# Attention probabilities turned by way of memory and VectorE's block transposes instead of TensorE's

## The chip, the cores and the metric

One core of a Trainium2 chip runs the whole kernel. The metric is the device time of one execution in microseconds; lower is better. TensorE multiplies matrices into the banks of PSUM, VectorE and ScalarE do the elementwise work, GpSimd ("POOL") some of it, and SyncE ("SP") issues the transfers between the chip's memory and SBUF.

## The reference, cut to what matters

One layer on x of 2048 x 1024 in float32: a token mixer with two head groups, then a mixture of experts. The change touches the second head group, a sliding-window attention with 8 query heads, 2 key heads, head width 64, chunks of 64 and a window of two chunks:

```python
s = jnp.einsum('bnigrd,bnjgd->bngrij', qc, kb) * (d ** -0.5)
s = s - slopes[:, :, None, None] * dist
s = jnp.where(valid[None, :, None, None, None, :], s, -jnp.inf)
sink = jnp.broadcast_to(sinks.reshape(1, 1, Hkv, R, 1, 1), s.shape[:-1] + (1,))
p = jax.nn.softmax(jnp.concatenate([s, sink], axis=-1), axis=-1)[..., :-1]
o = jnp.einsum('bngrij,bnjgd->bnigrd', p.astype(v.dtype), vb)
```

## The kernel before

The mixer runs in steps 0 to 17 over 16 tiles of 128 rows; five engines each run their own program, and only semaphores tie them. Steps 2 to 15 are a loop over pairs of steps. In step i the projections of tile i are made (qk, v, g, kv, qb), and what is left of tile i-1 (gated linear attention, window attention, output projection) and of tile i-2 (router) is finished. TensorE's order in a step is that of the list JOBS: qk, att, dS, v, router, pT, g, og, ob, kv, la, qb, xT, wo, s, keT. The jobs take the eight PSUM banks in turn, and a job first waits until the last user of its bank has been copied out (bank_free).

The softmax of a tile of 128 queries: the four s jobs at the end of step i-1 make the scores (L500). VectorE adds the slopes (L849) and takes the maximum; ScalarE takes the exponentials (L610). At the start of step i, VectorE multiplies with the reciprocal of the sum (L705): the part for the 64 keys of the chunk before the tile goes to pp, a view of the gate tile g_t, and the part for the tile's own 128 keys stays in sc. The product with the values contracts over keys, so keys must lie on partitions: TensorE turns p with twelve 128x128 transposes (L317: pTp from g_t, pTc0 and pTc1 from sc), ScalarE copies each bank into pTp and pTc (L533), and the ob job multiplies (L449 the tile's own keys, L458 the chunk before).

Around it in TensorE's order: the router job of step i (L407) multiplies u2T in two halves of the array; ScalarE copies both halves into the tile halves (L527, L528) and a small product on TensorE sums them (L418). That product stands behind the pT jobs and ahead of g:

```python
        if runs(INDEX["router"], i):
            wait(pe, sem("halves_ready"), i - 1)
            pe.matmul(bk["router"][:, P:P + NR], halves[0:100, :], C["twice"][0:100, :], start=True, stop=True)\
                .then_inc(sem("router_summed"), 1)
```

Step 16 has no projections any more but still has the pT jobs and a router; step 17 has a router and no pT.

Two tiles already go through memory: mixA (the result of the gated attention) is stored by four transfers into a permuted place (L267), loaded as mixQ (L269), and VectorE's transpose of 32x32 blocks (L806) makes mixT of it; h is stored and loaded back in quarters for the router (L272, L277) and turned by L726. The transfers of the mixer are all issued by SP in program order: loads of x and xT for the next tile (L250, L253), store of v2 (L256), load of x for h (L261), the mixA path, store of h and its quarters.

VectorE's order around the change: p (L705), keys (L712), qk bias (L714), turn of u2T (L726), h scaled (L684), causal mask (L735), states (L742, L749), v bias (L760), diagonal (L668), logits (L767), g bias (L777), gated output (L784).

Of the kernel before, what the change touches and what calls it, by code (L numbers as in the profile page):

```python
# [24 lines left out]
P = 128  # L25
# [27 lines left out]
SPARE = 2 * P  # L53
WIDTHS = (P, P + TAIL // 2, MAIN)
# [63 lines left out]
def mixer(nc, sem, bank, A, C, scratch, ctx):  # L118


    def sb(name, shape, dt=F32):
        return ctx.enter_context(nc.sbuf_tensor(name, shape, dt))
# [34 lines left out]
    g_t = sb("g_t", [P, VA])  # L157
    E = sb("decays", [P, 3, QKA])
    dec = sb("dec", [P, 4])
    keT = sb("keT", [P, QKA])  # L160
# [15 lines left out]
    pTp = sb("pTp", [P, 4, P])  # L176
    pTc = sb("pTc", [P, HB, P])
# [67 lines left out]
    def sp_iter(sp, i, par):  # L245

        if not isinstance(i, int) or 1 <= i < NT - 1:
            wait_apart(sp, rider, (sem("ss1_ready"), i + 1))
            nxt = i + 1 if isinstance(i, int) else (i + 1) & (NT - 1)
            sp.dma_start(x[:, :], tile_rows(A["x"], nxt)).then_inc(sem("x_loaded"), 16)  # L250
            wait_apart(sp, rider, (sem("uT_ready"), 2 * i + 2))
            src = A["x_t"][nxt] if isinstance(nxt, int) else A["x_t"][bass.ds(nxt, 1)].rearrange("o p k q -> p (o k) q")
            sp.dma_start(xT[:, :, :], src).then_inc(sem("xT_loaded"), 16)  # L253
        if not isinstance(i, int) or i >= 2:
            wait_apart(sp, rider, (sem("v2_ready"), i - 1))
            sp.dma_start(tile_rows(scratch["v2"], i - 2), h[:, par, :]).then_inc(sem("v2_stored"), 16)  # L256
        if not isinstance(i, int) or i < NT:
            if isinstance(i, int) and i == 1:
                clear_spare(sp)
            wait_apart(sp, rider, (sem("v2_stored"), 16 * (i - 1)))  # L260
            sp.dma_start(h[:, par, :], tile_rows(A["x"], i)).then_inc(sem("xr_loaded"), 16)  # L261
# [19 lines left out]
    def runs(k, i):  # L281

        name, lag = JOBS[k][:2]
        if name == "mixAT":
            return isinstance(i, int) and i == NT
# [18 lines left out]
    def pe_iter(pe, i, par):  # L304
# [10 lines left out]
        def transposes(name, src, n):  # L315
            for c in range(n):
                m = pe.transpose(bk[name][:, c * P:(c + 1) * P], src(c), ident)  # L317
            m.then_inc(sem(name + "_done"), 1)
# [123 lines left out]

        if on("ob0") and on("ob1"):
# [3 lines left out]
            for a in range(2):  # L447
                for gg in range(2):
                    m = pe.matmul(bk[f"ob{a}"][gg * HD:(gg + 1) * HD, 0:2 * P], vb[:, 1 - par, gg * HD:(gg + 1) * HD],  # L449
                                  pTc[:, 4 * gg + a:4 * gg + 4:2, :], start=True, stop=first_tile, skip_group_check=True)  # L450
                if first_tile:
                    m.then_inc(sem("ob_done"), 1)
            if not first_tile:
                for a in range(2):
                    r = slice(64 * a, 64 * a + 64)
                    for gg in range(2):
                        vp = vlo[:, gg * HD:(gg + 1) * HD] if a == 0 else vb[64:128, par, gg * HD:(gg + 1) * HD]
                        m = pe.matmul(bk[f"ob{a}"][gg * HD:(gg + 1) * HD, 0:2 * P], vp, pTp[r, 2 * gg:2 * gg + 2, :],  # L458
# [7 lines left out]
        last = isinstance(i, int) and i == NT  # L466
# [45 lines left out]
    def act_iter(act, i, par):  # L512
# [16 lines left out]
        if old:  # L529
            for n, (name, dst) in enumerate((("pTp", pTp[:, :, :]), ("pTc0", pTc[:, 0:4, :]), ("pTc1", pTc[:, 4:8, :]))):  # L530
                wait(act, sem(name + "_done"), i)
# [33 lines left out]
        if new:  # L565
# [17 lines left out]
            wait(act, sem("gm_ready"), i)  # L583
            act.activation(g_t[:, :], g[:, :], ACT.Abs).then_inc(sem("g_abs"), 1)
# [73 lines left out]
    def dve_iter(v_, i, par):  # L658
# [37 lines left out]
        if old:  # L696
# [7 lines left out]
            for dst, lo, hi in ((pp[:, :, :], 0, CHUNK), (sc[:, :, CHUNK:], CHUNK, WK)):  # L704
                dve.tensor_tensor(dst, sc[:, :, lo:hi], rden.unsqueeze(2).to_broadcast([P, HB, hi - lo]), ALU.mult)\  # L705
                    .then_inc(sem("p_ready"), 1)
# [56 lines left out]
        if old2:  # L763
# [5 lines left out]
            if isinstance(i, int) and i > NT:  # L769
# [3 lines left out]
                normalise_h(t)  # L773
        if new:
# [19 lines left out]
        if new:  # L794
# [19 lines left out]
            v_.wait_ge(sem("cum_ready"), 2 * i + 1)  # L814
            chunks = cum[:, :].rearrange("p (n t) -> p n t", t=CHUNK)
# [734 lines left out]
def program(nc, A):  # L1550
    with ExitStack() as ctx:
# [16 lines left out]
        scratch = {"h": nc.dram_tensor("h_dram", (SEQ + SPARE, D), F32).ap(), "v2": nc.dram_tensor("v2_dram", (SEQ, D), F32).ap(),  # L1568
                   "mix": nc.dram_tensor("mix_dram", (P, VA), F32).ap()}
# [213 lines left out]
```

## Time and profile before

| | us |
|---|---|
| median of three runs | 1778.04 |
| the three runs | 1775.43, 1778.04, 1778.35 |
| profiled execution | 1777.08 |
| its span, first to last instruction | 1774.8 |
| TensorE busy | 1710.6 |

The profile is that of one execution; a time in it is counted from the first instruction. The mixer fills the first 935 us or so, routing and experts the rest. Every timeline gives the start of a group of instructions, the time that the group covers, engine, line, operation, result and operands. A bracket at the end of a row says how long the engine stood idle ahead of it and what ended that.

### The profile page before, as it was taken

What the parts mean: (1) busy time and instruction counts of PE and PEld (TensorE: products, weight loads), DVE (VectorE), ACT (ScalarE), POOL (GpSimd) and SP (SyncE); (2) the same over time, 40 slices, a digit from 0 to 9 for tenths busy, and PEclk for the clock granted to TensorE, in tenths of its full rate; (3) what the DMA queues carried; (4) which work ended last, traced back from release to release, by engine and by line L of the source; (5) the groups of instructions that cost most, each with busy time, mean ns of one, the idle gap of its engine ahead of it and who ended that gap; (6) DMA issues with size and microseconds to landing.
All of it is one profiled execution on the core that took longest, in us unless ns stands there. A gap on an engine that the chain in (4) does not pass through costs nothing. (4 is left out here: it accounts for less than half of the span.)

```text
span 1774.8 us, 31842 instructions
## 1 busy us (share of the span) xinstructions
PE 1710.6 (96%) x11222; PEld 1271.9 (72%) x11223; DVE 669.0 (38%) x1721; ACT 503.7 (28%) x1318; POOL 387.6 (22%) x522
## 2 busy tenths in 40 slices
PE   6899999999999999999968999999999999999996
PEld 5676675766757667676647788778878788878784
DVE  1344345543455434554357222222222222222222
ACT  1444424444244442444423111111111111111111
POOL 0001011010100101001011234334434344434333
PEclk9999999999999999999989999999999999999998
DMA  9521122211222112121124889889999999989994
GB/s 356 119 74 47 60 83 71 71 47 59 83 71 71 45 61 83 71 71 43 63 93 151 299 293 353 309 308 329 325 332 340 301 339 330 339 306 350 324 313 138
DMA packets 156873, 333.69 MB, mean 188 GB/s; under 512 B 23797, under 2 KB 43482, under 8 KB 156836
## 3 DMA queue, kind: packets, MB, share of 16 engines
q1 hardware_dynamic: 131204, 277.82, 46.0%
q0 software_dynamic: 24768, 55.26, 8.8%
q8 instruction: 25, 0.41, 0.1%
q10 hardware_dynamic: 864, 0.10, 0.0%
q14 instruction: 12, 0.10, 0.0%
HBM read 298.74 MB, written 63.70 MB: 204 GB/s over the span
## 5 line engine op out<-in xcount | busy, mean ns | idle before, releaser
L328 PE MATMUL bank<-uT,w_in_sb 128*128 128x128 f32 x2304 | 277.2, 279 | 2.3 <-DVE uT L676 2.3
L328 PEld LDWEIGHTS bank<-uT,w_in_sb 128*128 128x128 f32 x2304 | 268.3, 195 | 11.1 <-issue 8.9
L1324 PEld LDWEIGHTS bank<-xT,wts 128*128 128x128 f32 x2048 | 248.6, 191 | 29.9 <-issue 22.8
L1324 PE MATMUL bank<-xT,wts 128*128 128x128 f32 (+2 forms) x2048 | 253.9, 283 | 9.5 <-DVE sums L1449 4.5
L322 PE MATMUL bank<-w_in_sb,uT 128*128 128x512 f32 (+1 forms) x768 | 261.5, 494 | 0.0
L1337 PE MATMUL bank<-xT,wts 128*128 128x128 f32 (+2 forms) x2048 | 247.9, 282 | 0.0
L1337 PEld LDWEIGHTS bank<-xT,wts 128*128 128x128 f32 x2048 | 245.0, 191 | 0.0
L1365 PE MATMUL bank<-wts,hT 128*128 128x512 f32 x512 | 232.9, 597 | 0.0
L350 PE MATMUL bank<-w_out_sb,mixT 128*128 128x512 f32 x512 | 222.7, 593 | 1.5 <-ACT mixT L550 0.8
L322 PEld LDWEIGHTS bank<-w_in_sb,uT 128*128 128x128 f32 x768 | 127.1, 190 | 110.2 <-issue 110.2
L872 POOL TENSOR_SCALAR ss<-ss 128x1 f32<-128x1 f32 (+1 forms) x49 | 9.4, 192 | 803.0 <-ACT junk L600 432.6
L350 PEld LDWEIGHTS bank<-w_out_sb,mixT 128*128 128x128 f32 x512 | 96.0, 190 | 116.5 <-issue 114.3
L1365 PEld LDWEIGHTS bank<-wts,hT 128*128 128x128 f32 x512 | 92.2, 190 | 97.6 <-issue 97.6
L1433 DVE TENSOR_TENSOR hT<-bank,sg 128x160 f32<-128x160 f32 x128 | 41.5, 325 | 251.4 <-PE bank L1337 251.4
L1389 ACT ACTIVATE squares<-sums_quarters 128x256 bf16<-128x256 f32 x32 | 13.3, 417 | 371.5 <-DVE sums_quarters L1441 371.5
L1457 DVE SCALAR_TENSOR_TENSOR rows<-sums,means,fw 128x1024 f32<-128x1024 f32 x32 | 41.1, 1285 | 145.1 <-issue 125.0
L1204 POOL DMA_INDIRECT sums<-h_dram,movec x32 | 35.8, 1118 | 196.3 <-DMA h_dram<-sums_quarters,movec 195.4
L1392 ACT ACTIVATE squares<-sums 128x1024 bf16<-128x1024 f32 x32 | 33.8, 1057 | 152.2 <-DVE sums L1449 152.2
L1449 DVE SCALAR_TENSOR_TENSOR sums<-bank,gatec,sums 128x512 f32<-128x512 f32 x64 | 47.7, 746 | 67.4 <-PE bank L1365 67.3
L1379 ACT ACTIVATE sg<-bank 128x160 f32<-128x160 f32 x128 | 38.9, 304 | 116.8 <-PE bank L1324 114.9
L610 ACT ACTIVATE sc<-sc,sm 128x192 f32<-128x192 f32 x128 | 56.3, 441 | 50.5 <-DVE sm L861 50.5
L1291 PEld LDWEIGHTS bank<-ident,xg 128*128 128x128 f32 x330 | 39.4, 141 | 17.5 <-issue 17.5
(261 smaller groups left out, 1836.8 us busy)
## 6 DMA issues: line engine op xcount, KB each, us to landing
wts<-w_gate_in SPq DMA_DIRECT2D x32, 2048.0 KB, 10.0
wts<-w_up_in SPq DMA_DIRECT2D x32, 2048.0 KB, 10.5
wts<-w_down_in SPq DMA_DIRECT2D x32, 2048.0 KB, 11.0
x_sb<-x_in SPq DMA_DIRECT2D x17, 512.0 KB, 3.9
xT_in<-x_t_in SPq DMA_DIRECT2D x17, 512.0 KB, 4.8
w_in_sb<-w_in_in SPq DMA_DIRECT2D x4, 2048.0 KB, 12.0
h_sb<-x_in SPq DMA_DIRECT2D x16, 512.0 KB, 3.3
h_dram<-h_sb SPq DMA_DIRECT2D x16, 512.0 KB, 2.6
```

What stands on the lines that cost most here:

```text
L322: m = pe.matmul(bk[name][:, col:col + hi - lo], uT[:, k, :], w_in[:, k, lo:hi], start=k == 0, stop=k == KD - 1)
L328: m = pe.matmul(bk[name][0:hi - lo, col:col + P], w_in[:, k, lo:hi], uT[:, k, :], start=k == 0, stop=k == KD - 1)
L350: m = pe.matmul(bk[f"wo{n}"][:, :], mixT[:, k, :], w_out[:, k, n * 512:(n + 1) * 512], start=k == HA, stop=k == HA - 1)
L610: act.activation(sc[:, hh, :], sc[:, hh, :], ACT.Exp, bias=nm[:, hh:hh + 1], accum_out=sums[:, hh:hh + 1])
L1291: m = pe.transpose(XB[j % 2][:, c * P:(c + 1) * P], src, ident)
L1324: m = pe.matmul(G[m_ % 2][:, 0:w], wg[:, k, m_ * P:(m_ + 1) * P], xT[:, k, 0:w], start=k == 0, stop=k == KD - 1)
L1337: m = pe.matmul(U[m_ % 2][:, 0:w], wu[:, k, m_ * P:(m_ + 1) * P], xT[:, k, 0:w], start=k == 0, stop=k == KD - 1)
L1365: m = pe.matmul(YB[half][:, :], hT[:, k, 0:P], wd[:, k, half * 512:(half + 1) * 512], start=k == 0, stop=k == KF - 1)
L1379: act.activation(sg[:, m_, 0:n_], G[m_ % 2][:, 0:n_], ACT.Silu).then_inc(sem(pre + "sg_ready"), 1)
L1433: nc.vector.tensor_tensor(hT[:, m_, 0:n_], U[m_ % 2][:, 0:n_], sg[:, m_, 0:n_], ALU.mult)\
L1449: nc.vector.scalar_tensor_tensor(base[:, cols], YB[half][:, :], gatec[:, 0:1], base[:, cols], ALU.mult, ALU.add)\
L1457: nc.vector.scalar_tensor_tensor(rows[:, :], base[:, :], mean[:, 2:3], K["fw"][:, :], ALU.mult, ALU.mult).then_inc(sem("scaled"), 1)
```

## The change

In steps 1 to 15 TensorE no longer turns p, and ScalarE no longer copies it. VectorE writes p in a permuted column order into p4, a view of 1536 columns over the tiles that hold decays, keT and g_t, which now lie together in one tile. SP stores it with four transfers (one for each 32 partitions) into a place in memory, and loads it back as pT, 128 x 1536, with one transfer. VectorE turns the 32x32 blocks of pT in place; pTcq and pTpq are views of it with which the ob job reads its moving operand. New waits: VectorE's p waits for keT_done (TensorE has read keT); SP's stores for p_ready, its load for the stores and the last ob; VectorE's turn for the load; the decays (VectorE, ScalarE by way of it) and g_t (ScalarE) for the stores. The step 16 stays as it was.

```diff
+PW = HB * WK // 4
+    ekg = sb("decays_keys_gates", [P, 4 * QKA + VA])
+    p4 = ekg[:, :].rearrange("p (a r) -> p a r", a=4)
-    pTp = sb("pTp", [P, 4, P])
-    pTc = sb("pTc", [P, HB, P])
+    pT = sb("pT", [P, PW * 4])
+    pTcq = pT[:, :].rearrange("p (t r) -> p t r", t=4)[:, :, 0:HB * TAIL].rearrange("p t (h j) -> p h t j", h=HB)
+    pTpq = pT[:, :].rearrange("p (t r) -> p t r", t=4)[:, :, HB * TAIL:].rearrange("p t (c j) -> p c t j", c=4)
...
             sp.dma_start(xT[:, :, :], src).then_inc(sem("xT_loaded"), 16)
+        if not isinstance(i, int) or 1 <= i < NT:
+            wait_apart(sp, rider, (sem("p_ready"), 2 * i), (sem("p_moved"), 80 * (i - 1)))
+            turned = scratch["p"].rearrange("(a j) (t r) -> t j a r", a=4, t=4)
+            for t in range(4):
+                sp.dma_start(turned[t], p4[t * TAIL:(t + 1) * TAIL, :, :]).then_inc(sem("p_moved"), 16)
         if not isinstance(i, int) or i >= 2:
             wait_apart(sp, rider, (sem("v2_ready"), i - 1))
             sp.dma_start(tile_rows(scratch["v2"], i - 2), h[:, par, :]).then_inc(sem("v2_stored"), 16)
+        if not isinstance(i, int) or 1 <= i < NT:
+            wait_apart(sp, rider, (sem("p_moved"), 80 * i - 16), (sem("ob_done"), 2 * (i - 1)))
+            sp.dma_start(pT[:, :], scratch["p"]).then_inc(sem("p_moved"), 16)
...
+        if name in ("pTp", "pTc0", "pTc1"):
+            return isinstance(i, int) and i == NT
...
-                                  pTc[:, 4 * gg + a:4 * gg + 4:2, :], start=True, stop=first_tile, skip_group_check=True)
+                                  (pTc if last else pTcq)[:, 4 * gg + a:4 * gg + 4:2], start=True, stop=first_tile, skip_group_check=True)
...
-        if old:
-            for n, (name, dst) in enumerate((("pTp", pTp[:, :, :]), ("pTc0", pTc[:, 0:4, :]), ("pTc1", pTc[:, 4:8, :]))):
-                wait(act, sem(name + "_done"), i)
+        if isinstance(i, int) and i == NT:
+            for n, (name, dst) in enumerate((("pTp", pTp), ("pTc0", pTc[:, 0:4, :]), ("pTc1", pTc[:, 4:8, :]))):
+                wait(act, sem("pT_done"), n + 1)
...
             wait(act, sem("gm_ready"), i)
+            wait(act, sem("p_moved"), 80 * i - 16)
             act.activation(g_t[:, :], g[:, :], ACT.Abs).then_inc(sem("g_abs"), 1)
...
+                wait(v_, sem("keT_done"), i)
+                dve.tensor_tensor(p4[:, :, 0:HB * TAIL].rearrange("p a (h j) -> p h a j", h=HB),
+                                  sc[:, :, CHUNK:].rearrange("p h (a j) -> p h a j", a=4),
+                                  rden.unsqueeze(2).unsqueeze(3).to_broadcast([P, HB, 4, TAIL]), ALU.mult)
+                for n in range(2):
+                    dve.tensor_tensor(p4[:, 2 * n:2 * n + 2, HB * TAIL:].rearrange("p a (c j) -> p c a j", c=4),
+                                      sc[:, n::2, 0:CHUNK].rearrange("p c (a j) -> p c a j", a=2),
+                                      rden[:, n::2].unsqueeze(2).unsqueeze(3).to_broadcast([P, 4, 2, TAIL]), ALU.mult)\
+                        .then_inc(sem("p_ready"), 1)
...
                 normalise_h(t)
+        if not isinstance(i, int) or 1 <= i < NT:
+            wait(v_, sem("p_moved"), 80 * i)
+            dve.transpose(pT[:, :], pT[:, :]).then_inc(sem("pT_ready"), 3)
         if new:
             wait(v_, sem("g_done"), i + 1)
...
             v_.wait_ge(sem("cum_ready"), 2 * i + 1)
+            wait(v_, sem("p_moved"), 80 * i - 16)
...
-            wait(v_, sem("pTc1_done"), i)
```

## Rows read from the trace of the kernel before

**Rows 1.** The page's first part: busy time, share of the span, instructions.
```profile
PE 1710.6 (96%) x11222; PEld 1271.9 (72%) x11223; DVE 669.0 (38%) x1721; ACT 503.7 (28%) x1318; POOL 387.6 (22%) x522
```

**Rows 2.** Stretches: length; busy PE, PEld, DVE, ACT, POOL; TensorE's clock; DMA share; GB/s.
```profile
60.00:70.00 10.00, 10.00 (x98) 9.71 (x97) 5.92 (x14) 4.60 (x19) 2.54 (x2) 0.80 0.95 311
70.00:100.00 30.00, 30.00 (x184) 21.22 (x181) 9.03 (x23) 7.37 (x21) 1.95 (x4) 1.00 0.07 20
100.00:897.00 797.00, 794.35 (x4997) 533.11 (x4995) 379.93 (x1044) 316.47 (x846) 75.28 (x116) 1.00 0.19 65
```

**Rows 3.** Timeline of TensorE in step 7.
```profile
408.39 1.07 PE L407 MATMUL bank<-u2T,w_r_quarters 128*36 128x128 f32 x16
409.39 0.65 PE L317 MATMUL bank<-ident,g_t 128*128 128x128 f32 x4
...
410.76 0.31 PE L418 MATMUL bank<-twice,halves 100*128 100x36 f32 x2
410.90 7.11 PE L322 MATMUL bank<-w_in_sb,uT 128*128 128x512 f32 x16
...
419.43 1.08 PE L449 MATMUL bank<-pTc,vb_sb 128*64 128x256 f32 x8
```

**Rows 4.** Timeline of TensorE in step 1, around the transposes.
```profile
76.95 0.60 PE L317 MATMUL bank<-ident,g_t 128*128 128x128 f32 x4
...
78.26 7.03 PE L322 MATMUL bank<-w_in_sb,uT 128*128 128x512 f32 x16
```

**Rows 5.** Timeline of ScalarE in step 7: the copies of the router's halves.
```profile
409.51 0.27 ACT L527 ACTIVATE halves<-bank 36x128 f32<-36x128 f32 x1 [7.68 <-PE bank L407]
409.79 0.27 ACT L528 ACTIVATE halves<-bank 36x128 f32<-36x128 f32 x1
```

**Rows 6.** Timeline of TensorE in step 17, which has no transposes of p.
```profile
932.24 1.07 PE L407 MATMUL bank<-u2T,w_r_sb 128*36 128x128 f32 x16 [0.87 <-DVE u2T L720]
933.95 0.41 PE L418 MATMUL bank<-twice,halves 100*128 100x36 f32 x2 [0.65 <-ACT halves L528]
934.20 4.52 PE L1028 MATMUL bank<-rank_c 128*128 128x256 f32 x12
```

**Rows 7.** Timeline of VectorE in step 7.
```profile
402.91 1.22 DVE L705 TENSOR_TENSOR sc<-sc,sm 128x1024 f32<-128x1024 f32 x1
...
404.78 1.23 DVE L726 STREAM_TRANSPOSE u2T<-u2T 128x1024 f32<-128x1024 f32 x1
...
413.90 0.25 DVE L767 SCALAR_TENSOR_TENSOR logits<-bank,ss,b_r_sb 128x36 f32<-128x36 f32 x1
...
429.53 0.71 DVE L806 STREAM_TRANSPOSE mixT<-mixQ 128x512 f32<-128x512 f32 x1 [2.62 <-DMA mixQ<-mix_dram]
```

**Rows 8.** Timeline of SP's queue in step 7: the mixA path.
```profile
423.70 1.78 SPq L267 DMA_DIRECT2D mix_dram<-mixA  x4
426.86 0.34 SPq L269 DMA_DIRECT2D mixQ<-mix_dram  x1
```

**Rows 9.** DMA issues: count, size, median us from issue to landing.
```profile
h_sb<-x_in SPq DMA_DIRECT2D x16, 512.0 KB, 3.3
h_dram<-h_sb SPq DMA_DIRECT2D x16, 512.0 KB, 2.6
...
mix_dram<-mixA SPq DMA_DIRECT2D x60, 64.0 KB, 1.8
...
alibi<-c_alibi_in SPq DMA_DIRECT2D x1, 768.0 KB, 7.7
```

**Rows 10.** Timeline of TensorE behind a long hole, without one, behind a short one.
```profile
59.49 0.66 PE L317 MATMUL bank<-ident,keT 128*128 128x128 f32 x2 [6.19 <-DVE keT L829]
59.94 9.27 PE L328 MATMUL bank<-uT,w_in_sb 128*128 128x128 f32 x64
...
115.48 7.31 PE L328 MATMUL bank<-uT,w_in_sb 128*128 128x128 f32 x64
...
914.50 7.10 PE L350 MATMUL bank<-w_out_sb,mixT 128*128 128x512 f32 x16 [0.84 <-ACT mixT L550]
```

More of the change, by code:

```diff
@@ L156, in mixer @@
     ls = la_t = sb("la_t", [P, QKA])
-    g_t = sb("g_t", [P, VA])
-    E = sb("decays", [P, 3, QKA])
+    ekg = sb("decays_keys_gates", [P, 4 * QKA + VA])
+    E = ekg[:, 0:3 * QKA].rearrange("p (a b) -> p a b", a=3)
+    keT = ekg[:, 3 * QKA:4 * QKA]
+    g_t = ekg[:, 4 * QKA:]
+    p4 = ekg[:, :].rearrange("p (a r) -> p a r", a=4)
     dec = sb("dec", [P, 4])
-    keT = sb("keT", [P, QKA])
     ke = sb("ke", [P, QKA])
@@ L175, in mixer @@
     sm = sb("sm", [P, 6, HB])
-    pTp = sb("pTp", [P, 4, P])
-    pTc = sb("pTc", [P, HB, P])
+    pT = sb("pT", [P, PW * 4])
+    pTc = pT[:, 0:HB * P].rearrange("p (h q) -> p h q", h=HB)
+    pTp = pT[:, HB * P:].rearrange("p (c q) -> p c q", c=4)
+    pTcq = pT[:, :].rearrange("p (t r) -> p t r", t=4)[:, :, 0:HB * TAIL].rearrange("p t (h j) -> p h t j", h=HB)
+    pTpq = pT[:, :].rearrange("p (t r) -> p t r", t=4)[:, :, HB * TAIL:].rearrange("p t (c j) -> p c t j", c=4)
     halves = sb("halves", [P, P])
@@ L317, in transposes @@
                 m = pe.transpose(bk[name][:, c * P:(c + 1) * P], src(c), ident)
-            m.then_inc(sem(name + "_done"), 1)
+            m.then_inc(sem("pT_done" if name[:2] == "pT" else name + "_done"), 1)
         def project(name, lo, hi, col=0, stop_inc=True):
@@ L441, in pe_iter @@
                         m.then_inc(sem("og_done"), 1)
+        last = isinstance(i, int) and i == NT
         if on("ob0") and on("ob1"):
@@ L457, in pe_iter @@
                         vp = vlo[:, gg * HD:(gg + 1) * HD] if a == 0 else vb[64:128, par, gg * HD:(gg + 1) * HD]
-                        m = pe.matmul(bk[f"ob{a}"][gg * HD:(gg + 1) * HD, 0:2 * P], vp, pTp[r, 2 * gg:2 * gg + 2, :],
+                        m = pe.matmul(bk[f"ob{a}"][gg * HD:(gg + 1) * HD, 0:2 * P], vp, (pTp if last else pTpq)[r, 2 * gg:2 * gg + 2],
                                       start=False, stop=True, skip_group_check=True)
@@ L465, in pe_iter @@
             project("kv", S_VB, IN_W, col=P).then_inc(sem("kv_done"), 1)
-        last = isinstance(i, int) and i == NT
         if last:
@@ L703, in dve_iter @@
             wait(v_, sem("gm_ready"), i)
-            for dst, lo, hi in ((pp[:, :, :], 0, CHUNK), (sc[:, :, CHUNK:], CHUNK, WK)):
-                dve.tensor_tensor(dst, sc[:, :, lo:hi], rden.unsqueeze(2).to_broadcast([P, HB, hi - lo]), ALU.mult)\
-                    .then_inc(sem("p_ready"), 1)
+            if isinstance(i, int) and i == NT:
+                for dst, lo, hi in ((pp[:, :, :], 0, CHUNK), (sc[:, :, CHUNK:], CHUNK, WK)):
+                    dve.tensor_tensor(dst, sc[:, :, lo:hi], rden.unsqueeze(2).to_broadcast([P, HB, hi - lo]), ALU.mult)\
+                        .then_inc(sem("p_ready"), 1)
+            else:
+                wait(v_, sem("keT_done"), i)
[6 more added lines that the diff above has]
+                                      rden[:, n::2].unsqueeze(2).unsqueeze(3).to_broadcast([P, 4, 2, TAIL]), ALU.mult)\
+                        .then_inc(sem("p_ready"), 1)
         if new:
@@ L1568, in program @@
         scratch = {"h": nc.dram_tensor("h_dram", (SEQ + SPARE, D), F32).ap(), "v2": nc.dram_tensor("v2_dram", (SEQ, D), F32).ap(),
+                   "p": nc.dram_tensor("p_dram", (P, 4 * PW), F32).ap(),
                    "mix": nc.dram_tensor("mix_dram", (P, VA), F32).ap()}
```

## The prediction

> **What bounds the kernel now.** The first view is the page's table of engines: TensorE is busy for 96% of the span, VectorE and ScalarE for less than half of it [rows 1]. The second view splits the span by stretches. From 100 to 897 us, the steady steps of the mixer, TensorE is busy for 794.35 of 797.00 us at a granted clock of 1.00, and the DMA engines for 19% of the time [rows 2]. So in the stage that the change touches the end is set by how much TensorE issues; the other engines wait for it. What they do counts only where TensorE must wait for them. The third view is TensorE's timeline of one step (step 7 of 0 to 17): router projection, the twelve 128x128 transposes of the probabilities (four of g_t, eight of sc), the small product that sums the router's two halves (L418), the g projection, and about 10 us later the value products of the window attention, L449 [rows 3]. The starts follow each other without a hole.
>
> **What is removed.** In steps 1 to 15 the twelve transposes go. In step 1, which has no router work, they take 78.26 - 76.95 = 1.31 us from their first start to that of the g projection [rows 4]. In step 7 they take 410.76 - 409.39 = 1.37 us [rows 3]. If nothing else happened, 1.31 + 14 x 1.37 = 20.5 us would go.
>
> The Trainium skill, page "VectorE: DVE Perf Modes", section "The three transpose paths", puts one 128x128 transpose (bf16) at 390 ns on TensorE and 311 ns on VectorE, and its rules for kernel authors send such a transpose to TensorE. By its figure the twelve would be 4.7 us per step and 70 us in all, an estimate from that page. Here twelve in a row take 1.37 us, 0.114 us each [rows 3], so the trace decides and the price is the smaller one.
>
> **What their removal uncovers.** The instruction behind the transposes, L418, waits for halves_ready: ScalarE must first copy the two halves of the router's result out of the bank. Those copies cannot start before the router's last product is done; they start at 409.51 and the second one ends at 409.79 + 0.27 = 410.06 [rows 5]. TensorE works in order. Today the transposes cover this wait: L418 starts at 410.76, after the copies are done. Without them TensorE is at L418 at 409.4 and must stand still. The trace shows this case too: in the very last step, 17, there are no transposes between router and L418. There the router starts at 932.24, L418 at 933.95 with "0.65 <-ACT halves L528" ahead of it, and the next product at 934.20 [rows 6]. From router start to the instruction behind L418 that is 1.96 us. In step 7 it is 410.90 - 408.39 = 2.51 us [rows 3]. The saving of a step is therefore 2.51 - 1.96 = 0.55 us and not 1.37: 0.82 us go into the wait and into a second pass of L418 that is no longer covered (0.25 us from L418 to the next start, against 0.14 today). A bound from the other side: the copies end at 410.06, and if L418 and the g projection followed with today's 0.14 us, the saving would be 410.90 - 410.20 = 0.70 us.
>
> Sum: 14 x 0.55 + 1.31 = 9.0 us; with the bound, 14 x 0.70 + 1.31 = 11.1 us.
>
> **What is added, and whether it fits.** ScalarE loses three copies per step and VectorE's write of p becomes three instructions in place of two; both lie beside TensorE's work. The new path is: VectorE writes p, SP issues four stores of 192 KB, waits for them, issues one load of 768 KB, VectorE turns 1536 columns in place, and only then may L449 start.
>
> - p is written by 402.91 + 1.22 = 404.13 [rows 7]; the third instruction is taken at 0.3 us, so 404.4.
> - From the first of four stores of the mixA path to the load behind them it is 426.86 - 423.70 = 3.16 us with 64 KB stores [rows 8]. The landing of a store is 1.8 us at 64 KB and 2.6 us at 512 KB [rows 9], so up to 0.8 us more: the load is issued at 407.6 to 408.4. The v2 store that SP has in between waits for VectorE's L684, which stands right behind L726 (404.78 + 1.23 = 406.0 [rows 7]) and is no longer than that, so it is through before the stores of p have landed.
> - A load lands after 2.7 us at 256 KB (mixQ, issued at 426.86 [rows 8], turned from 429.53 [rows 7]) and after 3.3 us at 512 KB [rows 9], which continues to 4.0 us at 768 KB; the only 768 KB load in the trace (alibi) took 7.7 us among the loads of the start [rows 9]. I take 4.0, since the DMA engines are 19% busy in these steps: landed at 412.4, with 410.9 (3.3 us) and 416.1 (7.7 us) as bounds.
> - VectorE comes to this wait after L767, 413.90 + 0.25 = 414.15 [rows 7], or up to 1.4 us earlier, as ScalarE's Square comes sooner. The turn of 1024 columns is 1.23 us [rows 7], that of 512 is 0.71 [rows 7], so 1536 cost 1.75: pT is ready at 415.9, in the bad case at 416.1 + 1.75 = 417.9.
> - TensorE is at L449 at 419.43 - 0.55 = 418.9. So it fits with 3.0 us to spare, and with 1.0 in the bad case.
>
> Behind the waiting turn on VectorE stands the g bias add L777, which itself waits for TensorE's g projection, 410.90 + 7.11 = 418.0 [rows 3]; nothing is held up. On SP, the load of x for h (L261) stands behind the pT load; it is used at the end of the step, by L839, behind the output projection. The stores of mixA (L267) come at 423.70 [rows 8], long after. p now lies over the decays and keT, so VectorE waits for keT_done and ScalarE for p_moved; the first is given at the end of the previous step, ahead of the softmax itself; the second falls with the landing of the four stores, and the decays and g_t are written again only behind the turn of mixQ at 429.53 [rows 7], 21 us after it. I put both at nothing; a late store would first eat that distance. In step 1, which starts while weights still come in, the DMA share from 70 to 100 us is 0.07 [rows 2]: when its p is written the start's loads are over, so it gets no charge of its own.
>
> The products of L449 and L458 now read their moving operand in runs of 32 columns, 384 apart. The router does so today in steps 2 to 16 (u2Q) and reads plain columns in step 17: 16 matmul records take 1.07 us both times [rows 3, 6]. So zero.
>
> The prediction: 1777.08 (the profiled execution; its span is 1774.8) - 9.0 = 1768.1 us, 0.5% less. The median of the runs shown is 1778.04, 1 us above that execution.
>
> **The rivals.**
> 1. *The whole 20.5 us is gained*: TensorE finds other work, or the copies come so early that L418 does not wait: 1756.6. Against it: step 17 shows the wait. Chance 0.06.
> 2. *pT comes late*: the turn becomes the bound. L449 would stand until pT is ready; each us beyond 418.9 costs 15 us. It eats the gain at 0.6 us (419.5), which needs the load to land at 417.7, 5.3 us later than I reckon and 1.6 beyond the worst bound; with a landing at 418.5, 0.8 us later, the run is at 1768.1 + 15 x 1.4 = 1789, slower. Chance 0.05.
> 3. *The holes cost TensorE its clock*: each step now has a hole of some 0.65 us. After the 6.19 us hole of step 0 the granted clock is 0.80 from 60 to 70 us [rows 2], part of it at the lower level of 1.2 GHz, and the 64 matmul records of qk take 9.27 us instead of 7.31 [rows 10]; 2 us in 14 steps is 28 us: 1796, slower. It decides if a hole this short suffices. Against it: behind the hole of 0.84 us at 914.50 the sixteen 512-column products take 7.10 us [rows 10], as in the full stretch (7.11 [rows 3]). Chance 0.03. By the Trainium skill, page "TensorE: Matmul & The Clock Gate", part 1, the slow clock is the default and only activity lifts it, which is the direction of this rival; the trace agrees for the long hole and not for the short one.
> 4. *The gain is eaten in small pieces*: transfers or waits that I put at zero cost 0.4 us a step or more, 15 x 0.4 = 6 us and more: 1774 to 1777. The nearest such price is a second 0.3 us instruction of VectorE, or the 0.8 us by which a larger store may land later, if it lay on the path. Chance 0.10.
>
> **How the numbers follow.** The forecast has 0.76, rival 1 0.06, rival 2 0.05, rival 3 0.03, rival 4 0.10. Of this kernel some 0.2% (3.6 us) can be told from no change. Faster by more: the forecast and rival 1, with a little of rival 4: 0.84. Within: most of rival 4, 0.09. Slower: rivals 2 and 3 less what they leave in the middle, 0.07. The three runs shown lie from 1.65 us below to 1.27 above the profiled one. The low end is 1777.08 - 11.1 - 1.65 = 1764.3; the high end is 1768.1 + 1.3 for the spread and 15 x 0.2 = 3 for a part of rival 4: 1772.4.
>
> **What would show it.** TensorE's timeline of a step has no L317 between router and L418, and L418 has a wait of 0.6 to 0.9 us for ScalarE's halves in steps 2 to 15; a step is 0.55 us shorter. VectorE's turn of 1536 columns takes 1.75 us and ends 2 to 4 us ahead of L449, which has no wait. The clock stays at 1.00. It is wrong if L449 waits for the turn, if L418 has no wait, or if matmul groups of other lines have become longer.

## The result, and the profile after

The changed kernel takes 1762.09 us (1761.97 to 1765.3) where the kernel before takes 1776.97 beside it: a ratio of 0.9921, 95% interval 0.9904 to 0.9938. The profiled execution took 1762.08 us, its span is 1759.8. Against the profiled execution of before (1777.08) that is 15.0 us less, where 9.0 were forecast; the time lies 2.2 us below the low end of the range, 1764.3. The sign was right, the range was not.

Lines have moved by 16 to 31: the router is L423 (was L407), the summing product L434 (L418), the projections L338 and L344 (L322, L328), the value products of the window attention L466 and L475 (L449, L458), the gate products of the experts L1355 (L1324).

First the page of the changed kernel (busy us, share of the span, instructions), then its stretches (length; busy PE, PEld, DVE, ACT, POOL; TensorE's clock; DMA share; GB/s), to be laid beside [rows 1, 2]:

```profile
PE 1690.6 (96%) x11042; PEld 1251.3 (71%) x11043; DVE 696.9 (40%) x1751; ACT 481.5 (27%) x1273; POOL 388.1 (22%) x522
```

```profile
60.00:70.00 10.00, 10.00 (x98) 9.47 (x97) 5.92 (x14) 5.27 (x21) 3.11 (x4) 0.85 0.48 161
70.00:100.00 30.00, 30.00 (x171) 20.35 (x171) 11.77 (x28) 6.74 (x22) 1.91 (x3) 1.00 0.42 123
100.00:888.00 788.00, 775.65 (x4824) 514.58 (x4822) 404.49 (x1070) 294.10 (x797) 75.25 (x116) 1.00 0.29 94
```

TensorE has 180 matmul records fewer, twelve in each of 15 steps, and is busy for 20.0 us less. In the mixer it now stands for 12.35 of 788 us (2.3 of them at the start of step 16), at a clock that is still 1.00. Where it stands is seen in its waits from 121 to 886 us (engine, line, what ended the wait: us in total, times, longest):

```profile
PE bank L434 <- ACT halves L544: 9.7, 14, 0.7
```

That is the whole list: fourteen waits of 0.69 us on average, for ScalarE's copies of the router's halves. One step, step 7, in the timelines of TensorE, VectorE and SP's queue, answers to [rows 3, 7, 8]:

```profile
403.95 1.07 PE L423 MATMUL bank<-u2T,w_r_quarters 128*36 128x128 f32 x16
405.67 0.41 PE L434 MATMUL bank<-twice,halves 100*128 100x36 f32 x2 [0.65 <-ACT halves L544]
405.92 7.11 PE L338 MATMUL bank<-w_in_sb,uT 128*128 128x512 f32 x16
...
414.45 1.08 PE L466 MATMUL bank<-pT,vb_sb 128*64 128x256 f32 x8
```

```profile
397.85 1.23 DVE L727 TENSOR_TENSOR decays_keys_gates<-sc,sm 128x1024 f32<-128x1024 f32 x1
399.00 0.75 DVE L731 TENSOR_TENSOR decays_keys_gates<-sc,sm 128x256 f32<-128x256 f32 x2
...
408.00 0.25 DVE L795 SCALAR_TENSOR_TENSOR logits<-bank,ss,b_r_sb 128x36 f32<-128x36 f32 x1
409.72 1.78 DVE L804 STREAM_TRANSPOSE pT<-pT 128x1536 f32<-128x1536 f32 x1 [1.47 <-DMA pT<-p_dram]
```

```profile
399.81 2.08 SPq L264 DMA_DIRECT2D p_dram<-decays_keys_gates  x4
402.41 0.36 SPq L267 DMA_DIRECT2D v_dram<-h_sb  x1
404.92 0.34 SPq L270 DMA_DIRECT2D pT<-p_dram  x1
```

And the two new transfers, with their size and the median from issue to landing:

```profile
p_dram<-decays_keys_gates SPq DMA_DIRECT2D x60, 192.0 KB, 3.0
pT<-p_dram SPq DMA_DIRECT2D x15, 768.0 KB, 4.4
```

From the router's start to the start of g it is 1.97 us (1.96 were forecast). The turn ends at 409.72 + 1.78 = 411.50, and L466 wants pT at 414.45: 2.95 us to spare (3.0 were forecast).

**Where the 15.0 us are.** The starts of the same instructions in the two profiled executions give a table. The mark of a step is its first score product of the gated attention (L376 before, L392 after).

| stretch | before | after | gain |
|---|---|---|---|
| start to the mark of step 1 | 69.14 | 68.46 | 0.68 |
| step 1 to step 2 | 53.58 | 52.27 | 1.31 |
| steps 2 to 15, mark to mark | 773.00 | 765.97 | 7.03 |
| mark of step 16 to expert 0 | 76.00 | 75.35 | 0.65 |
| expert 0 to the end | 803.07 | 797.73 | 5.34 |

The second and third rows are the mixer's steps: 8.34 us where 9.0 were forecast. The last row is not in the forecast at all: the experts' phase is untouched by the change, and a third of the gain lies there. Two views of that phase show what is shorter: its first 208 us (columns as above), and TensorE's waits in the whole of it. First the kernel before, then the changed one.

```profile
972.00:1180.00 208.00, 200.46 (x1381) 163.84 (x1381) 54.35 (x114) 35.90 (x83) 75.07 (x97) 1.00 0.90 311
```

```profile
PE bank L1324 <- DVE sums L1449: 4.5, 3, 1.8
PE bank L1324 <- issue: 2.8, 1, 2.8
PE bank L1324 <- DVE xT L1414: 1.0, 2, 0.9
```

```profile
962.00:1170.00 208.00, 205.77 (x1417) 170.36 (x1418) 54.51 (x119) 36.60 (x86) 75.30 (x97) 0.99 0.90 314
```

```profile
PE bank L1355 <- issue: 2.0, 1, 2.0
PE bank L1355 <- DVE xT L1445: 0.9, 1, 0.9
```

In equal windows TensorE works 5.31 us more after the change. By the starts of the experts, experts 0 to 8 take 228.5 us before and 223.8 after, and the rest 574.6 and 574.0: 4.7 of the 5.34 us lie in experts 0 to 8. Before, the first gate products of experts 1, 2, 6 and 8 wait 2.84, 1.78, 1.41 and 1.31 us; after, only that of expert 1 does (1.97). The view puts three of these waits down to VectorE's sums. That they are not the cause is seen at expert 6, in the timelines of TensorE and VectorE, first before, then after:

```profile
1118.93 1.35 PE L1324 MATMUL bank<-xT,wts 128*128 128x160 f32 x8 [1.41 <-DVE sums L1449]
1117.57 0.75 DVE L1449 SCALAR_TENSOR_TENSOR sums<-bank,gatec,sums 128x512 f32<-128x512 f32 x1 [2.12 <-PE bank L1365]
```

```profile
1106.18 4.10 PE L1355 MATMUL bank<-xT,wts 128*128 128x160 f32 x29
1106.39 0.75 DVE L1480 SCALAR_TENSOR_TENSOR sums<-bank,gatec,sums 128x512 f32<-128x512 f32 x1 [2.12 <-PE bank L1396]
```

After the change the gate product starts ahead of the same sums, so it does not need them. Before, TensorE's last product of expert 5 ends at 1117.52, and the register instructions of its own sequencer, ahead of the next product, run only from 1118.65. The same trace has a queue of the kind "instruction", whose records are pieces of 16 KB. The page's row of it (pieces, MB, share of 16 engines), before and after:

```profile
q8 instruction: 25, 0.41, 0.1%
```

```profile
q8 instruction: 20, 0.33, 0.1%
```

The times of its pieces behind the mixer, read from the records of that queue (us from the span's start):

```
before:  965.5 979.8 993.2 999.3 1019.3 1059.5 1116.3 1144.6 1155.1 1169.9 1175.8 | 1755.4 1758.8
after:   963.2 979.5 982.7 986.9 1010.0 1016.8 1033.1                             | 1740.4
```

Before, code is fetched during experts 0 to 8; in the changed kernel the last piece before the kernel's end comes in expert 2. That was the theory to test: TensorE's programme is 81 instructions shorter (the step with transposes stands three times in it, 36 transposes of two instructions each, and nine other instructions), so the experts' loop with its three branches by width starts at another place within the pieces.

### The profile page after: what moved, and what is told of

Its sections match the earlier page's. It is cut to its first block and busy times, and to the rows that moved or that the text cites. A ratio compares the mean times of both kernels' runs of the same rounds, so it can differ in the third digit from the quotient of the medians.

```text
span 1759.8 us, 31509 instructions
## 1 busy us (share of the span) xinstructions
PE 1690.6 (96%) x11042; PEld 1251.3 (71%) x11043; DVE 696.9 (40%) x1751; ACT 481.5 (27%) x1273; POOL 388.1 (22%) x522
## 5 line engine op out<-in xcount | busy, mean ns | idle before, releaser
L344 PE MATMUL bank<-uT,w_in_sb 128*128 128x128 f32 x2304 | 276.2, 279 | 2.3 <-DVE uT L693 2.3
L344 PEld LDWEIGHTS bank<-uT,w_in_sb 128*128 128x128 f32 x2304 | 267.4, 194 | 11.1 <-issue 8.9
L1355 PEld LDWEIGHTS bank<-xT,wts 128*128 128x128 f32 x2048 | 250.5, 192 | 22.8 <-issue 17.1
L338 PE MATMUL bank<-w_in_sb,uT 128*128 128x512 f32 (+1 forms) x768 | 261.4, 494 | 0.0
L1355 PE MATMUL bank<-xT,wts 128*128 128x128 f32 (+2 forms) x2048 | 254.8, 284 | 4.0 <-issue 2.0
L338 PEld LDWEIGHTS bank<-w_in_sb,uT 128*128 128x128 f32 x768 | 127.2, 190 | 110.7 <-issue 110.7
```

The lines of the kernel that those rows point to most:

```text
L338: m = pe.matmul(bk[name][:, col:col + hi - lo], uT[:, k, :], w_in[:, k, lo:hi], start=k == 0, stop=k == KD - 1)
L344: m = pe.matmul(bk[name][0:hi - lo, col:col + P], w_in[:, k, lo:hi], uT[:, k, :], start=k == 0, stop=k == KD - 1)
L1355: m = pe.matmul(G[m_ % 2][:, 0:w], wg[:, k, m_ * P:(m_ + 1) * P], xT[:, k, 0:w], start=k == 0, stop=k == KD - 1)
```

## The experiments

Letters in an expectation hold for that run alone. Ratios are to the kernel before on the same chip.

**The kernel before, unaltered.** Are the waits at the experts its own, or chance?

> The kernel before, unchanged, once more with a profile. The mixer's part of the gain is settled by the two traces (1.32 us in step 1, 14 x 0.50 in steps 2 to 15). Open are some 6 us more: 0.7 in step 0, 0.9 in step 16 and 5.3 in the experts, whose phase (first gate product to the end) takes 803.1 us in the trace of before and 797.8 in that of the change. Theory A (spread of executions): the waits of the gate product on VectorE's sums (1.78, 1.41, 1.31 us in the trace of before, none in that of the change) come and go from execution to execution; here the phase may as well be near 798 and the time near 1772. Theory B (they belong to the kernel before): the phase is again 802 to 804 us, with the same experts waiting, time 1775 to 1778.

Measured: 1779.74 us, 0.9998 (0.9986 to 1.0011). The waits are there again, at experts 1, 2, 6 and 8: 3.16, 2.12, 1.47 and 2.45 us; the experts' phase of this execution is 806.18 us, and the code is fetched in the same eleven pieces. They belong to the kernel. Their size changes from execution to execution by some us.

**The kernel before without the turns of p.** The twelve transposes and their copies go out, and nothing takes their place.

```
-        if old:
+        if isinstance(i, int) and i == NT:                 # ScalarE's copies
+            dve.memset(pTp[:, :, :], 0.01)
+            dve.memset(pTc[:, :, :], 0.01)
```

> The kernel before without the twelve transposes and the three copies in steps 1 to 15; nothing is put in their place, so pTp and pTc hold a constant there (this part of the computation is left out). The added path (stores, load, turn) is not there. If the added path costs nothing, as the forecast has it: the mixer as in the changed kernel, first gate product of the experts at 962 +- 1 us, L418 waiting 0.65 us for ScalarE in steps 2 to 15. If the added path costs something, it comes earlier than 961. For the experts: if their 5.3 us come from something that only the added path brings (the new place in memory, the longer queue), their phase is 802 to 804 as before and the time is 1766 to 1768; if they come from the shorter mixer or from spread, the phase is near 798 and the time near 1762.

Measured: 1774.54 us, 0.9982 (0.9968 to 0.9995). With constant probabilities the router sends the tokens elsewhere, so the experts have other widths and this total says little; its mixer is what counts. Its steps are those of the changed kernel, 52.27 for step 1 and then 55.1 and 55.0 in turn, and TensorE's only wait in the steady steps is the same one:

```profile
PE bank L420 <- ACT halves L530: 9.7, 14, 0.7
```

So in the mixer the path through memory and VectorE costs nothing: a kernel without any turn of p has no shorter step.

**The change with twelve transposes put back.** They turn a constant tile at the old place, and nobody uses the result.

```
+            for name in ("pTp", "pTc0", "pTc1"):
+                for c in range(4):
+                    pe.transpose(bk[name][:, c * P:(c + 1) * P], ident, ident)
```

> The changed kernel with twelve transposes of a constant tile put back at their old place in TensorE's order in steps 1 to 15; nobody reads their results. Theory of the forecast (the gain is the transposes' time less the wait that they hid): the wait of L418 is gone, a step is 55.5 us again, the first gate product of the experts is at 971 to 972 us, the time within 3 us of before, 1774 to 1778, although the added path is all there. Rival (the gain comes from elsewhere, as ScalarE's three copies): the step stays at 55.0 us.

Measured: 1778.95 us, 1.0004 (0.9992 to 1.0016). Steps are 55.55 again and the list of TensorE's waits in the mixer is empty. So TensorE's own time is all that the mixer gains. This programme is about as long as before's again, and the waits at experts 2 and 6 are back too (2.04 and 1.60 us, phase 801.76): it couples the two gains, and cannot tell what the second one is.

**The change with the summing product moved behind the first products of g.** If L434 only waits, two products put ahead of it should hide the wait.

```
+            for k in range(KD):
+                m = pe.matmul(bk["g"][:, 0:C_LR - C_G], uT[:, k, :], w_in[:, k, C_G:C_LR], start=k == 0, stop=k == KD - 1)
+                if k == 0 and runs(INDEX["router"], i):
+                    router_sum()
```

> The changed kernel with the summing product L418 moved behind the first of the eight blocks of the g projection, so that 0.87 us of g lie between the router and it. Theory (0.82 of the 1.37 us of a step go into the wait of L418): no wait there, a step is 54.1 to 54.3 us instead of 55.0, 14 x 0.8 = 11 us less than the changed kernel: 1750 to 1753. Rival (the wait only moves, to the turn or the window attention): L418 has no wait but L466 gets one, and the time stays at 1760 to 1763.

Measured: 1751.45 us, 0.984 (0.9822 to 0.9858). The step in TensorE's timeline:

```profile
401.37 1.07 PE L423 MATMUL bank<-u2T,w_r_quarters 128*36 128x128 f32 x16
402.37 1.12 PE L443 MATMUL bank<-w_in_sb,uT 128*128 128x512 f32 x2
403.34 0.31 PE L434 MATMUL bank<-twice,halves 100*128 100x36 f32 x2
403.48 6.25 PE L443 MATMUL bank<-w_in_sb,uT 128*128 128x512 f32 x14
```

The wait is gone and the steps take 54.29 us, 1.26 less than before's 55.55; the forecast priced the bare transposes at 1.37. This version beats both kernels, and comes near to what rival 1 hoped for, but only once another order of instructions gives TensorE work for the hole. Of the 27 us by which it is faster than the kernel before (1778.66 beside it), the mixer's steps give 18.9; its experts' phase is short too (799.58).

**The same move in the kernel before.** There the transposes cover the copies, so that there should be nothing to gain.

> The kernel before with the summing product (L418) moved behind the first k block of g, as e4_sum_in_g did in the changed kernel. There the transposes stand between router and L418 and cover ScalarE's halves, so by the theory of the mixer there is nothing to gain: steps of 55.55, time 1775 to 1781. If the move itself saved something (a drain between two accumulation groups, say), the steps would be 54.8 and the time some 10 us less.

Measured: 1779.35 us, 1.0001 (0.9987 to 1.0015), steps of 55.56. The move pays only where the cover has gone.

**The change with the load of pT issued twice.** It makes the turn later by one load, to see whether rival 2 is real and from which point.

```
+            sp.dma_start(pT[:, :], scratch["p"]).then_inc(sem("p_moved"), 16)
+            wait_apart(sp, rider, (sem("p_moved"), 96 * i - 16))
             sp.dma_start(pT[:, :], scratch["p"]).then_inc(sem("p_moved"), 16)
```

> The changed kernel with a second load of pT behind the first: it does the same again, from the same memory, and the turn waits for it. It moves the turn later by one landing, 4.4 us by the trace, so that it ends some 1.5 us behind the point where L466 wants pT (its margin is 2.95 us). Rival 2 of the prediction, by its price of 15 us per us: 15 x 1.5 = 22 us slower than the change, 1782 to 1788, and the waits stand at L466. If the margin were larger than read, or the wait is taken up by another one later in the step, the time is 1762 to 1770.

Measured: 1778.47 us, 0.9994 (0.9981 to 1.0006): the gain is gone, though 3.5 us less was lost than the low end said. TensorE's waits in the mixer's steady steps; then, from the timelines of step 6, SP's two loads, VectorE's turn and TensorE's waiting products:

```profile
PE bank L468 <- DVE pT L806: 10.3, 13, 0.9
PE bank L436 <- ACT halves L546: 9.7, 14, 0.7
```

```profile
357.26 0.34 SPq L270 DMA_DIRECT2D pT<-p_dram  x1
361.67 0.32 SPq L272 DMA_DIRECT2D pT<-p_dram  x1
```

```profile
365.99 1.78 DVE L806 STREAM_TRANSPOSE pT<-pT 128x1536 f32<-128x1536 f32 x1 [5.32 <-DMA pT<-p_dram]
```

```profile
367.82 1.08 PE L468 MATMUL bank<-pT,vb_sb 128*64 128x256 f32 x8 [0.88 <-DVE pT L806]
```

In this step 6 the turn starts 8.73 us after the first load's issue, in step 6 of the change 4.51 after its only one, so the second load delays it by 4.2 us. The margin of step 6 in the change is 3.27 us and not the 2.95 of step 7, which is the smallest of steps 2 to 15 (up to 4.22, on average 3.36). 4.2 - 3.3 = 0.9 us are left over, and TensorE waits 0.88. The margin is confirmed to a tenth, and what goes past it is paid in steps 3 to 15, with 0.8 us on average. Step 1 became 3.5 us longer: L468 waits 1.83 us there, and behind this hole the granted clock is 0.76 from 86 to 93 us. (The profiled execution took 1783.31 us; 4.9 of them are holes at and in expert 2, of the kind that comes below.)

**81 instructions put back at the start of TensorE's programme.** Nobody waits for them; they only move the code behind them.

```
+            for _ in range(81):
+                pe.sem_inc(sem("pad"), 1)
             pe.wait_ge(sem("first_consts"), 6 * 16)
```

> The changed kernel with 81 semaphore increments that nobody waits for ahead of TensorE's first wait, as many instructions as the change took out of TensorE's programme (36 transposes of two hardware instructions each and nine more). They run before TensorE's first operand is there. Theory A (where the code lies: the experts' code stands 81 instructions earlier in the changed kernel, and its three branches then need fewer 16-KB pieces of code to be fetched during the experts): with 81 put back the fetches between 1010 and 1180 us come back, experts 2, 6 and 8 wait 1.3 to 2.5 us each at their first gate product again, the experts' phase is 801 to 804 us (797.7 in the change) and the time about 1766 to 1768; the mixer is as in the change (expert 0 starts at about 962, steps of 55.0). Theory B (the experts' phase is shorter because the mixer ends earlier, or because the data that it reads are there sooner): the phase stays at 797 to 798.5 and the time at 1761 to 1763.

Measured: 1772.3 us, 0.9962 (0.9945 to 0.9979). One thing was wrong in the expectation: the increments take 0.153 us each and are not all over when the first operand is there, so TensorE's first product starts at 14.52 us where it started at 11.47 and 12.12 in two executions of the change. At the mark of step 1 the delay is 1.4 to 3.0 us (71.50 against 70.10 and 68.46); without it the time would be 1769.3 to 1770.9, which is 4.6 to 6.3 us above the change beside it (1764.64, below). The mixer's steps are those of the change. The experts' phase is that of before: 803.86 us, its fetches come in eleven pieces again, over 208 us (958.9 to 1167.1; before 965.5 to 1175.8), and in its first 208 us TensorE is busy for 200.53 (before 200.46, change 205.77):

```profile
965.00:1173.00 208.00, 200.53 (x1366) 163.94 (x1367) 54.51 (x119) 35.58 (x82) 75.32 (x97) 0.99 0.90 312
```

```profile
PE bank L1355 <- DVE sums L1480: 5.0, 3, 1.7
PE bank L1355 <- issue: 2.1, 1, 2.1
PE bank L1355 <- DVE xT L1445: 1.0, 1, 1.0
```

**175 instructions added to the kernel before, at the same place.** The expectation reckons with 64 bytes for an instruction, a size that no record here shows: then 81 + 175 = 256 instructions are one piece of 16 KB, and the experts' code lies within the pieces as in the changed kernel.

> The kernel before with 175 such increments ahead of TensorE's first wait: 175 + 81 is 256 instructions of 64 bytes, one whole piece of 16 KB, so that the experts' code stands at the same place within its piece as in the changed kernel, and TensorE's programme is longer by 256 than the change's. (The three counters of the transposes are made one, to have a free one for the pads; their order is unchanged.) Theory A (it is the place within the piece that counts): waits at experts 2, 6 and 8 gone, experts' phase about 798 against 803 to 806 in before, time 1771 to 1774. Theory C (it is the length of the whole programme): waits as in before or worse, 1777 to 1781. Mixer in each: steps of 55.55, expert 0 at about 972.

Measured: 1787.87 us, 1.0046 (1.0029 to 1.0064), slower, and for a reason that was overlooked: 175 increments of 0.153 us put off the first product to 28.88 us, 17.65 later than in the kernel before. At the mark of step 1 the delay is 15.6 to 17.0 us (86.18 against 70.55 and 69.14 in two executions of the kernel before). Behind that everything is as theory A has it: steps of 55.55, an experts' phase of 797.35, no wait at experts 2, 6 and 8; without the delay the time would be 1770.8 to 1772.2. A later start, as the 81 instructions also brought, does not lengthen the experts' phase by itself. A total that includes such a cost proves little, so the block was moved (below).

**The changed kernel again, beside these two.**

> The changed kernel unaltered, to see on one chip beside the others whether the 15 us are the same again and how its parts split: 1761 to 1763, mixer steps 55.0, expert 0 at 962, no wait over 0.3 us at the gate products of experts 2, 6 and 8, experts' phase 797 to 799. If the short experts' phase was chance, it shows waits as in before (phase 801 to 806).

Measured: 1764.64 us, 0.9909 (0.988 to 0.9939), an experts' phase of 796.65 and no wait at experts 2, 6 and 8. Not chance. The two executions of the change differ at expert 1, the first one first:

```profile
986.79 9.05 PE L1355 MATMUL bank<-xT,wts 128*128 128x128 f32 x64 [1.97 <-issue]
```

```profile
988.40 7.65 PE L1355 MATMUL bank<-xT,wts 128*128 128x128 f32 x64 [1.97 <-issue]
```

Behind a hole of the same length the granted clock is 0.70 from 986 to 991 us in the first and 1.00 from 988 to 993 in the second: such a hole can cost TensorE its clock besides, here 1.4 us, and by this too the phase changes from execution to execution.

**The 175 instructions as a block that is jumped over**, right ahead of the experts' loop.

```
+            n_over = pe.value_load(meta[0:1, NE + NOV:NE + NOV + 1], min_val=0, max_val=NOV)
+            with pe.If(n_over > NOV - 1):
+                for _ in range(170):
+                    pe.sem_inc(sem("pad"), 1)
```

> The kernel before with 175 instructions more in TensorE's programme again, but as a block of 170 increments behind a condition that is never true, right ahead of the experts' loop, so that they take room and are jumped over (a load of the condition and a branch are the other five; they cost under 1 us once). The 17.65 us by which run e6_before_pad175 started late do not arise. Theory A (the place of the experts' code): expert 0 starts at 972 to 974, no waits at experts 2, 6 and 8, experts' phase 797 to 799, time 1770 to 1773: that much of the change's gain can be had without the change. Theory C (the pads of e6_before_pad175 helped in another way, as by the later start): phase 803 to 806 and 1776 to 1781.

Measured: 1772.66 us, 0.9969 (0.9955 to 0.9982), as theory A has it. But two of ten executions took 1780.1 and 1780.2, and the profiled one is one of them, with a phase of 804.34. In it TensorE stops inside the gate products of expert 2, in the middle of a run of equal products:

```profile
1024.32 3.93 PE L1324 MATMUL bank<-xT,wts 128*128 128x160 f32 x27 [1.59 <-DVE sums L1449]
1030.86 6.78 PE L1324 MATMUL bank<-xT,wts 128*128 128x160 f32 x37 [2.61 <-issue]
```

One of the queue's pieces comes within that hole, at 1028.5 us, and the granted clock from 1024 to 1036 us is 0.86. A second profile shows an execution near the median:

> The kernel of e9_before_skip175 unaltered, for a second profile: the profiled execution there took 1780.14 us where the median of its ten is 1772.66, with a hole of 4.5 us inside the gate products of expert 2. Theory A: an execution near the median (1770 to 1774) has an experts' phase of 796 to 799 and no wait at experts 2, 6 and 8; one near 1780 again has its loss in the first three experts, during code fetches, and none later. Theory C: an execution near 1772 shows the waits of before and is shorter somewhere else, in the mixer or between mixer and experts.

Measured: 1771.34 us, and an experts' phase of 796.14. The same products in this execution, and the first 208 us:

```profile
1019.96 8.86 PE L1324 MATMUL bank<-xT,wts 128*128 128x160 f32 x64
```

```profile
973.00:1181.00 208.00, 206.09 (x1432) 170.51 (x1433) 53.78 (x114) 36.56 (x86) 75.37 (x97) 1.00 0.92 316
```

TensorE is busy for 206.09 of them (before: 200.46). By starts, experts 0 to 8 take 222.1 us here, 222.1 with the 175 increments, and 223.8 and 222.4 in the change; 228.5 and 232.1 in the kernel before and 229.9 with the 81 put back. What follows takes 574.0 to 575.2 us in all seven. The kernel before, not changed in anything that it computes, gains 0.31% (0.18 to 0.45), some 5.5 us, by the place of its experts' code.

## Why the prediction was off

Point by point, in the order of the prediction:

- *What bounds the kernel, and the price of the transposes.* Right. TensorE's time is all that counts in the mixer, and step 1 gained 1.31 us as read from [rows 4]. Putting twelve transposes back took exactly the mixer's gain away.
- *What their removal uncovers.* Right in place and nearly in size. L434 waits 0.65 and 0.73 us in turn; in steps with the shorter wait the step is 0.54 us shorter, as read from step 17 [rows 6], in the others 0.45. A step gains 0.50 on average and not 0.55, which is 0.7 us over the run. The bound of 0.70 was never reached: the second, uncovered pass of L434 did cost what [rows 6] said.
- *What is added.* Right in the end by two errors that cancel, and that is luck. The stores landed after 3.0 us and not 1.8 to 2.6, the load after 4.4 and not 4.0, so that pT was there 1.8 us later than taken, seen from the step's router (409.72 is 414.16 in the clock of [rows 3]; 412.4 was the estimate). But VectorE came to its wait at 408.25 (412.69 there), and not at 414.15, since L795 stands earlier, as the prediction allowed. So it is the load that ends the wait, in every step, and not VectorE that comes last. The turn took 1.78 us (1.75). The margin of step 7 came out at 2.95 us against 3.0, and the doubled load shows that margins are real. In step 1 it is only 0.71 us (2.62 in the second profile): the reason given for no charge there, a DMA share of 0.07 from 70 to 100 us, did not hold. The share is 0.42 after the change, with the new transfers and with two groups (h_dram, h_sb) that SP issued at 59.5 to 67.4 us before and now issues behind the load of pT, at 75.7 to 81.7. It cost nothing, but barely.
- *The strided operand at zero.* Right: the eight products of L466 take 1.08 us as those of L449 did [rows 3].
- *The rivals.* The clock stayed at 1.00 in the mixer with fourteen holes of 0.7 us. pT is not late, but would be with 3 us more. The full gain needs a new order of instructions; then it comes to 1.26 us a step. Of small pieces (rival 4) only the 0.05 us a step named above were lost.
- *The sum.* This is the step that failed. It took the change to act on the mixer alone and had no term for anything behind it. The mixer's steps gave 8.34 us of the 9.0. To this came 5.34 us in the experts' phase, and 1.33 us at the two ends of the mixer. The 5.34 us come from the place of the experts' code, shown from both sides: with 81 instructions put back into the change they are lost (200.53 us busy of 208), and with 175 put into the kernel before they are won (206.09). With the 81 instructions and without their late start the change would be 8.6 to 10.2 us faster than the kernel before beside it (1769.3 to 1770.9 against 1779.53), where 9.0 were forecast.
- *The range.* Its low end held only the bound of the one uncertain term of the mixer and the spread of three executions. A side effect in another phase was not among the cases, so the range could not hold it.

Of the 1.33 us at the ends of the mixer, the 0.68 ahead of step 1 are within what unaltered kernels show: 69.14 and 70.55 us in two executions of the kernel before, 68.46 and 70.10 in two of the change. The 0.65 behind step 16 came again in the change's second profile (75.34 against 76.00 and 76.07). There a hole of 8.7 us ends at the router, in both kernels, and the granted clock behind it is lower; the eight transposes that step 16 keeps are a place where it is seen, first before, then after:

```profile
908.12 1.91 PE L317 MATMUL bank<-ident,sc 128*128 128x128 f32 x8
```

```profile
899.14 1.11 PE L333 MATMUL bank<-ident,sc 128*128 128x128 f32 x8
```

In the ten us from 905 (before) and from 896 (after) the mean granted clock is 0.72 and 0.84: a part of either stretch is at the lower level of 1.2 GHz, and a smaller one after the change. Why the clock came back sooner was not pursued.

**What stays open.** Why this place of the code needs fewer pieces than the other was not found: the records say when a piece came, and not which engine or address it was for. That padding TensorE's programme alone moves the pattern speaks for TensorE's code; a second queue of the kind "instruction", with pieces of 8 KB, brings none between 995 and 1740 us in either kernel. That each hole is a wait for a piece is argued and not shown: a piece comes within the holes inside a branch, and 0.8 and 1.2 us ahead of those at experts 2 and 6, but none within the hole at expert 8 in the first profile. No other length of padding was tried, so a period of 256 instructions is not shown either. Nor is it settled why a fetch is hidden in most executions and stops TensorE inside a branch in a few (at expert 2, with the skipped block and with the doubled load).

## What to carry to other kernels

Price a removed instruction twice: by its time on its engine, and by what then stands next, here a wait of 0.7 us that two products moved ahead of it hide. When an engine's programme gets shorter or longer, the code behind the edit lies elsewhere; here, with a loop of three branches behind it, that was worth 5.3 us beside the 8.3 of the change itself, so compare the phases that the edit did not touch before a total is put down to it. A control that only moves code (a block that is jumped over) tells the two apart, and one whose instructions run costs its own time.

## What the runs showed of the hardware

- Code comes in pieces while the kernel runs, on the queue read here in pieces of 16 KB, and among experts 0 to 8, in which such pieces come, TensorE stands still: in the kernel before 1.3 to 3.2 us at the first gate products of experts 1, 2, 6 and 8, and in two profiled executions of other versions 2.6 and 2.7 us inside a branch. Experts 2 and 6 are the first two in the branch of width 160, experts 1 and 8 the second ones in those of 128 and 144; the first in that of 144, expert 7, has no such hole. With the experts' code placed otherwise the same loop has them at expert 1 only, or behind the skipped block at experts 0 and 1. The Trainium skill, page "Runtime: NRT & Kernel Launch", section "Instruction fetch mechanics", says that code is refilled in 16 KiB blocks of 256 instructions, that fetching ahead is sequential, and that a taken branch to a target outside the present window must fetch it before execution goes on. The traces agree with the block in bytes (16384 in every record of this queue; the second one has 8192), the run with 175 is in line with 256 instructions, and the holes stand where the loop takes its branches, but for the two inside one. It calls the crossing of a block mostly hidden: that holds in the mixer's steps of the change, where five pieces come from 140 to 329 us and TensorE has no wait of this kind, and not for the 27 products into expert 2's branch in the profiled run of the skipped block, where the hole was 2.61 us by the view.
- A semaphore increment that nobody waits for takes TensorE 0.153 us: 94 more of them in a row put off the first product from 14.52 to 28.88 us.
- Fourteen holes of 0.7 us in the mixer left the granted clock at 1.00. Behind one of 1.83 us (load issued twice, step 1) it is 0.76 from 86 to 93 us, so that a part of this stretch is at the lower level of 1.2 GHz; behind one of 1.97 us it is 0.70 in one execution of the change and 1.00 in another.
- Four stores of 192 KB land 3.0 us after issue and a load of 768 KB after 4.4, with the DMA engines busy for 29% of the time; VectorE's block transpose of 1536 columns of four bytes takes 1.78 us.
